# Query and attention-gate weights of a head side by side: 256-column matmuls, post-processing per half block

## The edit

The query weights and the gate weights of a head lie side by side in a chunk, and one matmul of 256 columns replaces two of 128 columns. Segment 0 now projects query and gate of the first two token tiles of the block to come, segment 2 those of the last two. Squares, mean, power, normalisation, rope, tanh and gate are done per half block, each on half as many columns. The query transposes need both halves: they move from part 4 of segment 3 to part 2 of segment 4, and there they wait for the eviction of segment 3's conv projection (in a block with two conv projections they stay in segment 3). The query copy moves behind that eviction on VectorE. Both weight loads of the next head wait for the second half's projection.

```diff
-            def token_major(w, k, bank, half):
-                tt, kh = divmod(half, 2)
-                for kc in range(kh * 8, kh * 8 + 8):
-                    ins = pe.matmul(out=PS[:, bank, tt * 128:(tt + 1) * 128],
-                                    lhsT=HN[:, k % NQB, kc, tt * 128:(tt + 1) * 128], rhs=w[:, kc, :],
+            def qg_project(k, hp, bank, half):
+                t2, kq = divmod(half, 4)
+                tt = 2 * hp + t2
+                for kc in range(4 * kq, 4 * kq + 4):
+                    if half < 4 and hp == 0 and kc % 8 == 0:
+                        pe.wait_ge(d_wqa[kc // 8], 16 * (k // NQB + 1))
+                    ins = pe.matmul(out=PS[:, bank, t2 * 256:(t2 + 1) * 256],
+                                    lhsT=HN[:, k % NQB, kc, tt * 128:(tt + 1) * 128], rhs=WQG[:, kc, :],
                                     start=(kc == 0), stop=(kc == KC - 1))
...
+            def wait_qg_read(k, hp):
+                pe.wait_ge(v_qn, NPAIR + 2 * k + hp + 1)
+                pe.wait_ge(v_gate, 2 * k + hp + 1)
...
                 elif seg == 2:
                     if half == 0:
-                        pe.wait_ge(v_qn, NPAIR + k + 2)
-                    gate_project(k + 1, bank, half)
+                        wait_qg_read(k + 1, 0)
+                    qg_project(k + 1, 1, bank, half)
                 elif seg == 3:
                     if half == 0:
                         wait_conv_read(pe, n0)
-                    if half == 4:
-                        pe.wait_ge(v_gate, k + 2)
+                    if half == 4 and NSLOT[k] == 2:
+                        wait_qg_read(k + 1, 1)
                         q_transposes(k + 1, other)
                     conv_project(n0 + 1, range(2 * half, 2 * half + 2))
                 elif seg == 4:
                     if half == 0:
+                        wait_qg_read(k + 1, 1)
+                    if half == 2:
+                        wait_conv_read(pe, n0 + 1)
+                        q_transposes(k + 1, other)
+                    if half == 6 and k in HALO_IN:
                         pe.wait_ge(v_qt, k + 2)
-                    if half == 4 and k in HALO_IN:
-                        wait_conv_read(pe, n0 + 1)
                         conv_halo(HALO_IN[k], other, 0)
...
+            def q_half(k, hp, bank):
+                q_ms(k, hp)
+                gate(k, hp, bank)
+                q_norm(k, hp, bank)
+                q_rope(k, hp)
...
                 if k + 1 < NBLK:
-                    qk_ms(NPAIR + k + 1)
-                    q_post(k + 1, seg_bank(k, 0))
+                    q_half(k + 1, 0, seg_bank(k, 0))
                     conv_evict(n0)
-                    gate(k + 1, seg_bank(k, 2))
-                    qt_copy(k + 1, seg_bank(k, 2))
+                    q_half(k + 1, 1, seg_bank(k, 2))
                     if NSLOT[k] >= 3:
                         conv_evict(n0 + 1)
+                    qt_copy(k + 1, seg_bank(k, 3 if NSLOT[k] >= 3 else 2))
...
                 if k % NQB == 2 and h + 1 < NQH:
-                    pool.wait_ge(s_q, k + 2)
-                    pool.dma_start(out=WQA[:, 0, :], in_=wq_d[h + 1]).then_inc(d_wq, 16)
-                    pool.wait_ge(s_ga, k + 2)
-                    pool.dma_start(out=WQA[:, 1, :], in_=wga_d[h + 1]).then_inc(d_wga, 16)
+                    pool.wait_ge(s_qg, 2 * (k + 2))
+                    for i in range(2):
+                        pool.dma_start(out=WQA[:, i, :], in_=wqa_d[h + 1, i]).then_inc(d_wqa[i], 16)
```

More of the change, by code:

```diff
@@ L121, in build_program @@
     wkv_d = din("wkv", [4, 128, 2048])
-    wq_d = din("wq", [NQH, 128, 2048])
-    wga_d = din("wga", [NQH, 128, 2048])
+    wqa_d = din("wqa", [NQH, 2, 128, 2048])
     wcv_d = din("wcv", [32, 128, 2048])
@@ L184, in build_program @@
     TC = GT[:, 1, :]
-    WQ = WQA[:, 0, :].rearrange("p (k c) -> p k c", k=KC)
-    WGA = WQA[:, 1, :].rearrange("p (k c) -> p k c", k=KC)
+    WQG = WQA[:, :, :].rearrange("p h (k c) -> p (h k) c", c=256)
     WCF = [WR[:, 0, :], WR[:, 1, :], MIX[:, 6, :], MIX[:, 7, :]]
@@ L231, in build_program @@
         d_wc = [sem("d_wc%d" % i) for i in range(4)]
-        d_wq = sem("d_wq")
-        d_wga = sem("d_wga")
+        d_wqa = [sem("d_wqa0"), sem("d_wqa1")]
         d_wo = [sem("d_wo%d" % i) for i in range(4)]
@@ L244, in build_program @@
         s_hcx = sem("pe_halo_cx")
-        s_q = sem("pe_q")
-        s_ga = sem("pe_ga")
+        s_qg = sem("pe_q_ga")
         s_qt = sem("pe_q_tr")
@@ L325, in load_tabq @@
                 if k > 0:
-                    sp.wait_ge(v_qb, NPAIR + k)
+                    sp.wait_ge(v_qb, NPAIR + 2 * k)
                 src = tabk_d[qb * 512:(qb + 1) * 512].rearrange("(t p) c f -> p t c f", p=128)
@@ L351, in _ @@
                 load_tabq(k)
-            sp.wait_ge(s_ga, NBLK)
+            sp.wait_ge(s_qg, 2 * NBLK)
             load_xo(1)
@@ L410, in q_transposes @@
             def q_transposes(k, bank):
-                pe.wait_ge(v_qb, NPAIR + k + 1)
+                pe.wait_ge(v_qb, NPAIR + 2 * k + 2)
                 psb = PS[:, bank, :].bitcast(BF16)
@@ L422, in o_transposes @@
                 ins.then_inc(s_ot, 1)
-            def token_major(w, k, bank, half):
-                tt, kh = divmod(half, 2)
-                for kc in range(kh * 8, kh * 8 + 8):
-                    ins = pe.matmul(out=PS[:, bank, tt * 128:(tt + 1) * 128],
-                                    lhsT=HN[:, k % NQB, kc, tt * 128:(tt + 1) * 128], rhs=w[:, kc, :],
-                                    start=(kc == 0), stop=(kc == KC - 1))
[L430 to L435, removed]
-                if half == 7:
[L437 to L444, removed]
+            def qg_project(k, hp, bank, half):
[6 more added lines that the diff above has]
+                                    lhsT=HN[:, k % NQB, kc, tt * 128:(tt + 1) * 128], rhs=WQG[:, kc, :],
+                                    start=(kc == 0), stop=(kc == KC - 1))
+                if half == 7:
+                    ins.then_inc(s_qg, 1)
+            def wait_qg_read(k, hp):
+                pe.wait_ge(v_qn, NPAIR + 2 * k + hp + 1)
+                pe.wait_ge(v_gate, 2 * k + hp + 1)
             def conv_project(n, kcs):
@@ L500, in fill @@
                         o_transposes(k - 1, other)
-                    q_project(k + 1, bank, half)
+                    qg_project(k + 1, 0, bank, half)
                 elif seg == 1:
@@ L528, in fill @@
                     if half == 0:
-                        wait_conv_read(pe, n0 + 1)
+                        pe.wait_ge(v_qt, k + 2)
                         if k in HALO_IN:
@@ L556, in _ @@
             for half in range(8):
-                q_project(0, 4, half)
+                qg_project(0, 0, 4, half)
             pe.wait_ge(a_kt, NPAIR - 2)
@@ L564, in _ @@
             for half in range(8):
-                gate_project(0, 1, half)
+                qg_project(0, 1, 1, half)
             pe.wait_ge(a_kt, NPAIR - 1)
@@ L569, in _ @@
             conv_project(N1 - 1, range(KC))
-            pe.wait_ge(v_qn, NPAIR + 1)
+            wait_qg_read(0, 0)
             q_transposes(0, 4)
-            pe.wait_ge(v_gate, 1)
+            wait_qg_read(0, 1)
             scores(0)
@@ L629, in front_copy, with row_squares @@
                 act.copy(out=hn_dst(f, 0), in_=src).then_inc(a_ht, 1)
-            def row_squares(n, src):
-                for i in range(4):
+            def row_squares(n, i0, i1, src):
+                for i in range(i0, i1):
                     c = 4 * n + i
@@ L636, in row_squares @@
                     if i == 0 and n >= 2:
-                        act.wait_ge(v_qn, n - 1)
+                        act.wait_ge(v_qn, n - 1 if n - 2 < NPAIR else NPAIR + 2 * (n - 2 - NPAIR) + 2)
                     col = (n % 2) * 4 + i
@@ L644, in k_squares, with q_squares @@
                 act.wait_ge(s_kv, 2 * p + 2)
[L645 to L649, removed]
+                row_squares(p, 0, 4, lambda i: PS[:, b + i % 2, (i // 2) * 128:(i // 2 + 1) * 128])
+            def q_squares(k, hp, bank):
+                act.wait_ge(s_qg, 2 * k + hp + 1)
+                row_squares(NPAIR + k, 2 * hp, 2 * hp + 2,
+                            lambda i: PS[:, bank, (i % 2) * 256:(i % 2) * 256 + 128])
             def v_copy(p):
@@ L684, in halo_evict, with gate_tanh @@
                 act.copy(out=UHC, in_=PS[:, bank, 0:2]).then_inc(a_uh, 1)
-            def gate_tanh(k, bank):
-                act.wait_ge(s_ga, k + 1)
+            def gate_tanh(k, hp, bank):
+                act.wait_ge(s_qg, 2 * k + hp + 1)
                 if k >= 2:
                     act.wait_ge(v_og, k - 1)
-                act.activation(out=GATE[k % 2], in_=PS[:, bank, :], func=AF.Tanh, scale=0.5).then_inc(a_tga, 1)
+                src = PS[:, bank, :].rearrange("p (t c) -> p t c", t=2)[:, :, 128:256]
+                dst = GATE[k % 2][:, hp * 256:(hp + 1) * 256].rearrange("p (t c) -> p t c", t=2)
```

(125 more changed lines are left out.)

## The program it belongs to

```python
hn = rmsnorm(h, norm_in[layer])
proj = jnp.einsum('bsd,de->bse', hn, w_in[layer])
q, k, v, g_attn, cb, cc, cx, g_conv = jnp.split(proj, split_idx, axis=-1)
...
# gqa_attention: 8 query heads, 2 kv heads, head_dim 128
q = rmsnorm(q.reshape(B, S, N_Q_HEADS, HEAD_DIM), q_norm).transpose(0, 2, 1, 3)
q = apply_axial_rope(q, tables) * (HEAD_DIM ** -0.5)
...
s = jnp.einsum('bkgqd,bksd->bkgqs', qblk, k).astype(jnp.float32)
p = jax.nn.softmax(s, axis=-1).astype(v.dtype)
return jnp.einsum('bkgqs,bksd->bkgqd', p, v)
...
attn = gqa_attention(q, k, v, q_norm[layer], k_norm[layer], tables) * jax.nn.silu(g_attn)
conv = short_conv(cb, cc, cx, conv_w[layer], conv_b[layer]) * jax.nn.silu(g_conv)
h = h + jnp.einsum('bse,ed->bsd', jnp.concatenate([attn, conv], axis=-1), w_out[layer])
return rmsnorm(h, norm_final)
```

## Where the time went without the edit

| What | Value |
| --- | --- |
| TensorE busy, span | 1522.4 us, 96% |
| TensorE busy from 330 us to 1325 us (attention) | 995.00 us of 995.00 |
| ScalarE, VectorE busy, span | 817.5 us, 580.7 us |
| Mean granted TensorE clock of this core | 0.990 |
| Query and gate matmuls, 128 columns (L427) | 4096, 264.9 us busy |
| Exponential of a step (L727) | 1116 ns |
| Square of a tile of 128 columns (L639) | 285 ns, and 209 ns to read its sum |
| Power on GpSimd (L1024) | 1022 ns |
| Normalisation of a tile of 128 columns (L797) | 345 ns |
| One of six rope operations, 256 columns | 418 to 425 ns |

### Profiler output for the unedited kernel

How to read it: one execution, slowest core, us unless ns; L and a number is a source line. 1 busy time by engine, 2 the same in 40 slices (tenths; PEclk the granted TensorE clock), 3 DMA queues, 4 the chain that set the end, 5 groups by cost and what they waited for, 6 DMA issues and landing times.

```text
span 1587.3 us, 35611 instructions; the slowest of 8 cores (1582.4 to 1587.3 us)
## 1 busy us (share of the span) xinstructions
PE 1522.4 (96%) x13904; PEld 970.0 (61%) x13904; DVE 580.7 (37%) x1176; ACT 817.5 (52%) x1164; POOL 114.9 (7%) x172
## 2 busy tenths in 40 slices
PE   2799999999999999999999999999999999999996
PEld 1355555567667667776767677766777675444443
DVE  2577667612431242223331333124322342233333
ACT  2555355255566666666666556655666667111111
POOL 1111111100000000000010000000000001000000
PEclk9799999999999999999999999999999999999998
DMA  9554454101210211121031321121112138244432
GB/s 201 189 169 143 131 162 130 31 14 22 48 29 21 48 21 22 30 47 21 8 62 28 61 48 24 26 48 21 22 25 51 21 61 170 97 160 159 153 141 104
DMA packets 41431, 117.84 MB, mean 74 GB/s; under 512 B 3378, under 2 KB 24114, under 8 KB 32818
## 3 DMA queue, kind: packets, MB, share of 16 engines
q1 hardware_dynamic: 31332, 79.86, 15.0%
q0 software_dynamic: 9936, 35.69, 13.4%
HBM read 134.45 MB, written 16.78 MB: 95 GB/s over the span
## 4 chain that ended last, share of the span: by engine, by line
PE 94%; DMA 2%; SPq 1%; ACT 1%; DVE 1%; issue 1%; ACTq 0%; POOLq 0%; POOL 0%; DVEq 0%
PE PS L452 28%; PE PS L485 15%; PE PS L427 14%; PE PS L604 14%; PE PS L472 14%; PE PS L399 7%; PE PS L379 2%; DMA MIX<-x_own 2%; SPq L328 1%; ACT PG L727 1%; PE PS L414 0%; PE PS L421 0%; PE PS L459 0%; SPq L340 0%; PE PS L407 0%
## 5 line engine op out<-in xcount | busy, mean ns | idle before, releaser
L727 ACT ACTIVATE PG<-PS,SMALL 128x1024 bf16<-128x1024 f32 x512 | 570.8, 1116 | 384.1 <-PE PS L472 383.0
L452 PE MATMUL PS<-HN,WR 128*128 128x512 bf16 x1792 | 443.3, 379 | 0.0
L485 PE MATMUL PS<-V,PG 128*128 128x129 bf16 x4096 | 316.6, 220 | 4.9 <-ACT PG L727 3.1
L485 PEld LDWEIGHTS PS<-V,PG 128*128 128x128 bf16 x4096 | 266.4, 98 | 84.9 <-issue 10.9
L452 PEld LDWEIGHTS PS<-HN,WR 128*128 128x128 bf16 x1792 | 171.5, 98 | 192.4
L427 PEld LDWEIGHTS PS<-WQA,HN 128*128 128x128 bf16 x4096 | 246.4, 98 | 44.7 <-issue 0.6
L427 PE MATMUL PS<-WQA,HN 128*128 128x128 bf16 x4096 | 264.9, 219 | 0.0
L604 PE MATMUL PS<-HN,MIX 128*128 128x512 bf16 x768 | 176.2, 379 | 0.0
L472 PE MATMUL PS<-QT,KT 128*128 128x512 bf16 x512 | 153.0, 381 | 1.4 <-DVE QT L844 1.4
L472 PE MATMUL PS<-OGQ,KT 128*128 128x512 bf16 x512 | 152.3, 379 | 0.0
L604 PEld LDWEIGHTS PS<-HN,MIX 128*128 128x128 bf16 x768 | 75.2, 98 | 90.6
(11 more groups left out here) (102 smaller groups left out, 1151.9 us busy)
## 6 DMA issues: line engine op xcount, KB each, us to landing
WR<-wcv POOLq DMA_DIRECT2D x28, 512.0 KB, 5.9
MIX<-x_own SPq DMA_DIRECT2D x11, 1024.0 KB, 6.3
WQA<-x_own SPq DMA_DIRECT2D x10, 1024.0 KB, 5.4
MIX<-x_oth SPq DMA_DIRECT2D x10, 1024.0 KB, 6.0
TAB<-tabk SPq DMA_DIRECT2D x32, 256.0 KB, 3.9
WQA<-x_oth SPq DMA_DIRECT2D x6, 1024.0 KB, 5.2
HN<-wout POOLq DMA_DIRECT2D x12, 512.0 KB, 15.0
WR<-x_own SPq DMA_DIRECT2D x6, 1024.0 KB, 5.2
```

The costliest lines, as they stand in the source:

```text
L452: ins = pe.matmul(out=PS[:, conv_bank(n), :], lhsT=WC[w_home(wi)][:, kc, :], rhs=HN[:, b, kc, :], start=(kc == 0), stop=(kc == KC - 1))
L485: ins = pe.matmul(out=PS[:, 4 + qt // 2, (qt % 2) * 256:(qt % 2) * 256 + 129], lhsT=PT[e % 3][:, i, qt * 128:(qt + 1) * 128], rhs=V1[:, h ...
L727: act.activation(out=PT[e % 3], in_=PS[:, 2 * (e % 2):2 * (e % 2) + 2, :], func=AF.Exp, bias=NEGB, scale=1.0).then_inc(a_ex, 1)
```

## Forecast, written ahead of the run

The prediction took TensorE, busy without a gap in the attention stage, as the bound. About 5 us less from wider matmuls and 6.5 us more from new waits (5 and 1.5) gave 1590 us, range 1585 to 1594.5.

## Timing with the edit

The kernel now needs 0.72% more time.

The kernel with the change takes 1599.69 us (median of 11 runs) against 1587.99 us before: a ratio of 1.0072, 95% interval 1.0062 to 1.0083, or 11.7 us slower. The forecast was 1590 us.

What follows compares the result with a forecast made beforehand.

Steps and rivals of the forecast that it cites:

- Whatever shortens TensorE's stream counts in full, and so does any new wait of it: Attention stage: TensorE is busy 995.00 of 995.00 us, so savings and new waits there both count in full.
- the list of new waits: Transposes at part 2 of segment 4, waiting for segment 3's eviction, and rope in the block with two conv projections.
- the sum, 5 us less and 6.5 us more, 1590 us: Whole kernel: matmul gain against new waits; within 0.2% given 0.46, slower by over 0.2% 0.32.
- The matmul term: Query and gate matmuls: 256 columns take 109.1 ns against 111.6 for the pair; 2.5 ns times 2048, about 5 us.
- the weight loads which vanish: Query and gate matmuls: these loads were already hidden, so their removal was given no gain.
- The new waits in front of the transposes: Part 2 of segment 4: seven blocks lose 0.2 us (conv-gate) and seven 0.5 us (conv-B), 5 us in all.
- the block with two conv projections: Its transposes wait directly for rope, about 1.5 us.
- The start of the attention stage keeps its length: Start of the attention stage: the shorter second half makes up for its later begin, so no change.
- Faster, if VectorE is a half microsecond earlier, 1584 us: Attention stage: new waits vanish and the matmuls' gain stays, 1584 us; faster by over 0.2% given 0.22.

## Looking back

### Why the prediction was wrong

The main cause of the 11.7 us: the last eight loads of output weights are issued 8.5 us (the last) to 10.6 us (the first) later than before, because GpSimd takes its program in order and the change put a second power, which waits for the second half of the query projection, ahead of them. TensorE then waits 11 us for the last of these weights in the first pass of the output projection, and behind the wait it works 2 us longer, at a granted clock that had fallen to 0.50. These 13.0 us stand against 0.4 us that the attention stage gained on the same core. With the loads put between the two powers, and all else of the change kept, the kernel took 1586.15 us against 1586.80 before; with nothing of the change but the late loads, it took 1598.60 us.

- "Whatever shortens TensorE's stream counts in full, and so does any new wait of it": right in the attention stage. The wait that counted came behind that stage, and the list of new waits did not have it.
- The step that failed is the sum, 5 us less and 6.5 us more, 1590 us: it put the output projection at no change, without a reason. It counted GpSimd's power only as a link on the way to VectorE's normalisation, and did not look at what stands behind the powers in GpSimd's own program. There the change has two powers ahead of the output-weight loads; the page before lists these loads with a median of 15.0 us to landing, and they are needed right after the attention stage. The slowest of them had 2.6 us to spare before. The term missing from the sum was 13.0 us: the output projection takes 246.8 us after and 233.9 us before.
- The Trainium skill (DMA: Bandwidth & Descriptors, section Anatomy of one DMA — SWDGE (gpsimd) path) says that a DMA engine waits on no semaphore and that any such wait "happens on the issuing sequencer before dispatch". The trace agrees: the eight loads left at 1324.69 us, right behind a power for which GpSimd had waited 12.89 us.
- The matmul term, 5 us from 2048 wide matmuls in place of 4096 narrow ones: right. 109.4 ns each were measured against 109.1 forecast, and with each wide matmul split in two again the attention stage took 5.0 us more (1034.9 against 1029.9 us). That the weight loads which vanish were hidden before, and have no share in this, no run shows, since the split brought the loads back too.
- The Trainium skill (TensorE: Matmul & The Clock Gate, section "Wait — 56ns, not 53.3ns?") gives a matmul of N columns, at the higher clock, N over 2.4 GHz and about 2.5 ns more. The trace agrees: 55.8 ns at 128 columns, 109.4 at 256 and 215.6 at 512.
- The new waits in front of the transposes, forecast at 5 us and 1.5 us more for the block with two conv projections: the mechanism was right and the sizes were off. Thirteen blocks lose 4.1 us, seven with a conv-gate eviction 0.35 us each (forecast 0.2) and six with a conv-B eviction 0.27 us each (forecast 0.5); the seventh block with conv-B loses nothing, and the block with two conv projections under 0.1 us. With the output-weight loads ahead of the second power and the transposes one part later the attention stage took 1029.9 us, and with these loads alone moved 1033.7 us on the same core, so these waits cost about 4 us.
- The start of the attention stage keeps its length: right. TensorE waits 1.2 us and 1.4 us there, before and after.
- "Faster, if VectorE is a half microsecond earlier, 1584 us": the waits vanished and the gain stayed when the transposes were moved, with the loads early: 1581.69 us, 5.1 us under the 1586.80 us of the kernel before on that chip. The change as it stands could not come there, since the late loads cost more than it can gain.

### What to carry to other kernels

When work is split in halves, follow every engine's program and not only the engines that do the work: whatever stands behind the second half's wait, a load for the next stage above all, moves with it. Look for loads whose landing time is near the distance to their use (here over 30 us for the slowest, with 2.6 us to spare), and issue them ahead of an instruction that waits. Half as many matmuls of twice the width save a fixed part for each matmul that goes, here about 2.5 ns (with its weight load), and that is a gain only where no new wait of the same size comes with it.

### What was not expected of the hardware

- The slowest of the output-weight loads took 33.5 us from issue to landing before and 36.3 us after, while the median over the whole run's conv weights, of the same 512 KB, is 5.7 to 5.9 us. After the change the DMA engines were wholly busy (a share of 1.01 to 1.06) from 1330 to 1355 us, with three loads of 1 MB that SyncE had issued at 1322.78, 1330.07 and 1334.00 us beside these eight. Before, with the eight in two groups of four, the engines were about as busy (0.99 to 1.04) from 1325 to 1350 us.
- One wait of 11 us at the head of a stage cost 2 us more than its length, since the granted clock fell to 0.50 in it and TensorE went on at that clock. In the kernel before with the late loads the same stretch took 7.17 us (1362.66 to 1369.83) for 20 matmuls, 2.9 us over the 4.3 us at full clock.
